# Attention of a float32 network on one core: values of two heads on two column groups of TensorE, softmax in two parts, largest query block first

**Profiler page.** How to read it: one execution, slowest core, us unless ns; L and a number is a source line. 1 busy time by engine, 2 the same in 40 slices (tenths; PEclk the granted TensorE clock), 3 DMA queues, 4 the chain that set the end, 5 groups by cost and what they waited for, 6 DMA issues and landing times.

```text
span 2717.1 us, 28636 instructions
## 1 busy us (share of the span) xinstructions
PE 2629.5 (97%) x9532; PEld 1704.4 (63%) x9532; DVE 1180.2 (43%) x2157; ACT 552.0 (20%) x1170; POOL 83.3 (3%) x117
## 2 busy tenths in 40 slices
PE   7998999999999999999998999999999889999998
PEld 3444444476444447888745888847743448888657
DVE  3046565152111117647275766611500756666313
ACT  2124002021000002213232322200311432222101
POOL 0001000000000001000020000000000100000000
PEclk9999999999999999999999999999999999999999
DMA  3223121226999963222112222223221002222223
GB/s 119 77 70 147 70 77 62 72 99 229 355 335 333 335 229 113 91 88 86 62 55 78 86 88 88 87 78 128 100 75 69 0 24 104 91 85 85 85 101 124
DMA packets 89056, 317.76 MB, mean 117 GB/s; under 512 B 9552, under 2 KB 11600, under 8 KB 88944
## 3 DMA queue, kind: packets, MB, share of 16 engines
q1 hardware_dynamic: 80096, 283.33, 29.4%
q10 hardware_dynamic: 5152, 19.92, 1.8%
q0 software_dynamic: 3728, 13.44, 1.6%
HBM read 294.56 MB, written 22.02 MB: 117 GB/s over the span
## 4 chain that ended last, share of the span: by engine, by line
PE 91%; DVE 5%; ACT 2%; issue 1%; DMA 0%; DVEq 0%; ACTq 0%; POOL 0%; SPq 0%; POOLq 0%
PE bank L567 35%; PE bank L1025 26%; PE bank L837 12%; PE bank L1004 3%; PE bank L1080 2%; PE bank L655 2%; PE bank L1204 2%; ACT R L1294 2%; DVE stat L1720 1%; PE bank L1089 1%; DVE R L1735 1%; PE bank L603 1%; PE bank L677 1%; PE bank L593 1%; PE bank L849 1%
## 5 line engine op out<-in xcount | busy, mean ns | idle before, releaser
L567 PE MATMUL bank<-arena,ring 128*128 128x256 f32 (+2 forms) x1840 | 564.2, 466 | 3.8 <-DVEq L2031 1.6
L567 PEld LDWEIGHTS bank<-arena,ring 128*128 128x128 f32 x1840 | 349.4, 190 | 213.4 <-issue 182.1
L567 PE MATMUL bank<-X,ring 128*128 128x512 f32 x912 | 399.3, 596 | 6.9 <-ACT X L1239 5.8
L837 PE MATMUL bank<-arena 128*128 128x512 f32 x768 | 332.7, 592 | 3.0 <-ACT arena L1440 1.9
L1025 PE MATMUL bank<-SQ,arena 128*128 128x256 f32 x1440 | 330.4, 379 | 0.0
L567 PEld LDWEIGHTS bank<-X,ring 128*128 128x128 f32 x912 | 174.0, 191 | 226.7 <-issue 225.2
L1025 PEld LDWEIGHTS bank<-SQ,arena 128*128 128x128 f32 x1440 | 273.6, 190 | 37.2
L837 PEld LDWEIGHTS bank<-arena 128*128 128x128 f32 x768 | 144.5, 190 | 178.5 <-issue 178.5
L1025 PE MATMUL bank<-X,ring 128*128 128x256 f32 x960 | 227.4, 379 | 0.0
L1025 PEld LDWEIGHTS bank<-X,ring 128*128 128x128 f32 x960 | 182.3, 190 | 25.6 <-issue 0.9
L1025 PE MATMUL bank<-SQ,ring 128*128 128x256 f32 x480 | 113.5, 379 | 0.9 <-DVE R L2345 0.9
(11 more groups left out here) (341 smaller groups left out, 2567.5 us busy)
## 6 DMA issues: line engine op xcount, KB each, us to landing
ring<-w_stream SPq DMA_DIRECT2D x336, 512.0 KB, 3.2
arena<-w_stream SPq DMA_DIRECT2D x192, 512.0 KB, 5.7
y_slots<-X ACTq DMA_DIRECT2D x1, 9216.0 KB, 26.2
y_slots<-arena ACTq DMA_DIRECT2D x16, 512.0 KB, 6.8
X<-x_t SPq DMA_DIRECT2D x2, 1024.0 KB, 8.6
x_tok<-arena ACTq DMA_DIRECT2D x1, 2048.0 KB, 6.6
out_t<-X SPq DMA_DIRECT2D x16, 128.0 KB, 2.2
part<-params SPq DMA_DIRECT2D x1, 824.0 KB, 10.9
```

The source lines that it names most:

```text
L567: mm = pe.matmul(mbank(t)[:, 0:width], w, r, start=(k == 0), stop=(k == len(rhs) - 1))
L837: mm = pe.matmul(bank[t % 4][:, :], w_, ERING[:, at:at + S], start=(k == 0), stop=(k == len(lhs) - 1))
```

**Timings so far.**

| what | value |
|---|---|
| time, median of 3 (range) | 2718.64 us (2717.52 to 2724.18) |
| profiled execution: time, span | 2718.92 us, 2717.1 us |
| busy over the span: PE, DVE, ACT, POOL | 97%, 43%, 20%, 3% |
| chain that ended last: PE, DVE, ACT | 91%, 5%, 2% |
| first attention, 215 to 276 us: busy PE, DVE, ACT | 51.89, 43.75, 26.95 us of 61; granted clock 0.92 |
| last attention, 2118 to 2216 us: busy PE, DVE, ACT | 86.86, 75.64, 47.29 us of 98; granted clock 1.00 |

**Reference program.**

```python
def chunk_causal_attention(q, k, v):                      # first block: 8 heads, 96 + 64 columns
    s = jnp.einsum('bqhd,bkhd->bhqk', qi, k) * scale      # for each block of 128 queries
    mask = key_chunk[None, :] <= q_chunk[:, None]         # chunks of 64
    pr = jax.nn.softmax(jnp.where(mask, s, -jnp.inf), axis=-1)
    return jnp.einsum('bhqk,bkhd->bqhd', pr, v)
...
def fox_mixer(x, w_in, b_f, w_out):                       # third block: 16 heads of 64 columns
    s = jnp.einsum('bhqd,bhkd->bhqk', q_blk, k) * scale + cum_blk[..., None] - cum[:, :, None, :]
    s = jnp.where(key_pos[None, :] <= qpos[:, None], s, -jnp.inf)
    p = jax.nn.softmax(s, axis=-1)
    return jnp.einsum('bhqk,bhkd->bhqd', p, v)
```

**Change tried.** Four things in both attentions. The query blocks are taken from q = 3, the largest, to q = 0. `maxima`, `exps` and `probabilities` work in two parts, q = 3 and 2, then q = 1 and 0: ScalarE may take the exponentials of the first part when its two maxima are scaled, and each part has its own reciprocal. `values` is divided: `transposes` stay one per head, and the products with the values are done once for two heads, one head on columns 0 to 63 and the other on columns 64 to 127 of the same bank, alternating, in two banks by halves of the queries; they come after the scores of the next head, and ScalarE copies two heads' outputs in two copies. `PTS` becomes two buffers. Of the two smaller copies of transposed blocks one goes from VectorE to ScalarE.

```diff
@@ -110,7 +110,7 @@
 SSM = dict(ZS=0, XBC=4096, Y=10240, SUMS=14336, T=18432, BT=18432, XDT=19456, ONE=23568, CB=25616, DT=26640,
            DTV=29712, DTE=30224, ACS=30736, TK=31248)
 FFN = dict(G=0, PAD=11264, T=13320, SUMS=24576, E=28672)
-FOX = dict(QH=0, KH=8192, V=16384, O=20480, PTS=24576, QB=25856, VB=26880, F=27392)
+FOX = dict(QH=0, KH=8192, V=16384, O=20480, PTS=24576, QB=25856, VB=26880, F=27392, PTS2=31488)
 ARENA = 32800
@@ -342,13 +342,21 @@
         ATT = {
             "att": dict(n=HEADS1, K=NOPE + ROPE, QH=ar(_m["QH"], 8), KH=ar(_m["KH"], 8), V=ar(_m["V"], 4, 512),
-                        O=ZB[:, 4:8], PR=R, PTS=arena[:, _m["PTS"]:_m["PTS"] + 1280],
+                        O=ZB[:, 4:8], PR=R, PTS=[arena[:, _m[k]:_m[k] + 1280] for k in ("PTS", "CQ")],
                         QB=ar(_m["QB"], 2), VB=ar(_m["VB"], 8, 64), scale=float((NOPE + ROPE) ** -0.5),
                         mask=cm("mask_mla"), h0=0),
             "fatt": dict(n=FOX_H, K=66, QH=ar(_x["QH"], 16), KH=ar(_x["KH"], 16), V=ar(_x["V"], 4, 1024),
-                         O=ar(_x["O"], 8), PR=R, PTS=arena[:, _x["PTS"]:_x["PTS"] + 1280],
+                         O=ar(_x["O"], 8), PR=R, PTS=[arena[:, _x[k]:_x[k] + 1280] for k in ("PTS", "PTS2")],
                          QB=ar(_x["QB"], 2), VB=ar(_x["VB"], 8, 64), scale=0.125, mask=cm("mask_fox"), h0=HEADS1),
         }
+        def transposed_tile(name, h, n):
+            return A0[name] + 4 * (h - h % 2) + 3 * (h % 2) + n
+        def values_tile(name, h, n):
+            return A0[name] + 4 * (h - h % 2) + 6 + n
         NORMS = {}
         total = dict(centred=0, n=0, scaled=0, squared=0)
@@ -667,45 +675,60 @@
                 K = a["K"]
                 def scores(h, i=None):
-                    per = 4 * 2
                     pe.wait_ge(att_q, lin(i, 2, a["h0"] + h + 1))
...
+                    for n in range(NT):
+                        q, t = NT - 1 - n, T0[name] + 4 * h + n
+                        m_read(pe, t - 4, i, 8)
                         k = a["KH"][0:K, h, 0:(q + 1) * P] if i is None else \
...
-                def values(h, i=None):
-                    per = 4 * 2
+                def transposes(h, i=None):
                     pe.wait_ge(att_prob, lin(i, 8, 4 * (a["h0"] + h + 1)))
-                    t = A0[name] + 4 * h
                     for n, blocks in enumerate((((0, 0), (1, 0), (2, 0), (3, 0)), ((1, 1), (2, 1), (3, 1)),
                                                 ((2, 2), (3, 2), (3, 3)))):
-                        a_read(pe, t + n - 4, i, per)
+                        t = transposed_tile(name, h, n)
+                        a_read(pe, t - 4, i, 8)
                         for m, (q, k) in enumerate(blocks):
-                            tr = pe.transpose(abank(t + n)[:, m * P:(m + 1) * P],
+                            tr = pe.transpose(abank(t)[:, m * P:(m + 1) * P],
                                               a["PR"][:, 4 * (h % 2) + q, k * P:(k + 1) * P], ident)
                         tr.then_inc(a_full, 1)
...
+                def values(h, i=None):
+                    pe.wait_ge(att_v, lin(i, 2, a["h0"] + h + 2))
+                    a_read(pe, transposed_tile(name, h, 2), i, 8)
+                    for n in range(3):
+                        a_read(pe, transposed_tile(name, h + 1, n), i, 8)
+                    for n, blocks in enumerate((((0, 0, 0), (1, 1, 512)),
+                                                ((0, 2, 256), (1, 2, 640), (2, 2, 896), (3, 3, 1152)))):
+                        t = values_tile(name, h, n)
+                        for k, q, at in blocks:
+                            cols = (2 * n + 2 - q) * P
+                            for e in range(2):
+                                mm = pe.matmul(abank(t)[64 * e:64 * e + 64, H - cols:H], a["VB"][:, 4 * e + k, :],
+                                               a["PTS"][e][:, at:at + cols], start=(k == 0), stop=(k == 2 * n + 1))
+                        mm.then_inc(a_full, 1)
+                n = a["n"]
                 scores(0)
-                with pe.Fori(0, a["n"] // 2 - 1) as i:
+                scores(1)
+                transposes(0)
+                scores(2)
+                transposes(1)
+                with pe.Fori(1, n // 2 - 1) as i:
                     scores(1, i)
-                    values(0, i)
+                    values(-2, i)
+                    transposes(0, i)
                     scores(2, i)
...
+                    transposes(1, i)
+                scores(n - 1)
+                values(n - 4)
+                transposes(n - 2)
+                transposes(n - 1)
+                values(n - 2)
             Xr = [X[:, k] for k in range(C8)]
             pe.wait_ge(constants_loaded, 16)
@@ -1282,44 +1305,48 @@
                 a = ATT[name]
                 def exps(h, i=None):
...
+                    for n in range(NT):
+                        if n % 2 == 0:
+                            act.wait_ge(att_nm, lin(i, 4, 2 * (a["h0"] + h) + n // 2 + 1))
+                        if n == 0 and (h >= 2 or i is not None):
+                            a_ready(act, transposed_tile(name, h - 2, 2), i, 8)
+                        q, t = NT - 1 - n, T0[name] + 4 * h + n
                         c = 8 * (h % 2) + q
...
-                def transposed(h, i=None):
-                    t = A0[name] + 4 * h
+                def transposed(h, n, i=None):
+                    t, at, w = transposed_tile(name, h, n), (0, 512, 896)[n], (512, 384, 384)[n]
                     a_ready(act, t, i, 8)
...
+                    act.activation(a["PTS"][h % 2][:, at:at + w], abank(t)[:, 0:w], ACT.Copy).then_inc(a_out[t % 4], 1)
+                def outputs(h, i=None):
+                    for n in range(2):
+                        t = values_tile(name, h, n)
+                        a_ready(act, t, i, 8)
+                        o = a["O"][:, h // 2, HALF[n]] if i is None else one(a["O"][:, bass.ds(i + h // 2, 1), HALF[n]])
+                        act.activation(o, abank(t)[:, 0:H], ACT.Copy).then_inc(a_out[t % 4], 1)
                 def step_of_heads(h, i=None):
-                    transposed(h - 1, i)
+                    transposed(h - 1, 0, i)
                     exps(h, i)
-                    output(h - 1, i)
+                    transposed(h - 1, 2, i)
+                n = a["n"]
                 exps(0)
-                with act.Fori(0, a["n"] // 2 - 1) as i:
+                step_of_heads(1)
+                step_of_heads(2)
+                with act.Fori(1, n // 2 - 1) as i:
+                    outputs(-2, i)
                     step_of_heads(1, i)
                     step_of_heads(2, i)
...
+                outputs(n - 4)
+                step_of_heads(n - 1)
+                transposed(n - 1, 0)
+                transposed(n - 1, 2)
+                outputs(n - 2)
             act.wait_ge(constants_loaded, 16)
             act.wait_ge(loaded, 32)
@@ -1707,52 +1734,58 @@
             def attention(name):
                 a = ATT[name]
...
+                def maxima(h, part, i=None):
+                    for n in (2 * part, 2 * part + 1):
+                        q, t = NT - 1 - n, T0[name] + 4 * h + n
                         m_ready(dve, t, i, 8)
                         dve.tensor_tensor(mbank(t)[:, q * P:(q + 1) * P], mbank(t)[:, q * P:(q + 1) * P],
                                           a["mask"], ALU.add).then_inc(att_masked, 1)
-                    for q in range(NT):
-                        t = T0[name] + 4 * h + q
+                    for n in (2 * part, 2 * part + 1):
+                        q, t = NT - 1 - n, T0[name] + 4 * h + n
                         c = 8 * (h % 2) + q
-                        dve.wait_ge(att_masked, lin(i, 8, 4 * (a["h0"] + h) + q + 1))
+                        dve.wait_ge(att_masked, lin(i, 8, 4 * (a["h0"] + h) + n + 1))
                         dve.tensor_reduce(stat[:, 16 + c:17 + c], mbank(t)[:, 0:(q + 1) * P], AX.X, ALU.max,
                                           negate=True).then_inc(att_max, 1)
...
+                    c = 8 * (h % 2) + 2 - 2 * part
+                    dve.wait_ge(att_max, lin(i, 8, 4 * (a["h0"] + h) + 2 * part + 2))
+                    dve.tensor_scalar(stat[:, c:c + 2], stat[:, 16 + c:18 + c], a["scale"], None, ALU.mult)\
                         .then_inc(att_nm, 1)
...
+                def probabilities(h, part, i=None):
+                    c = 8 * (h % 2) + 6 - 2 * part
+                    for n in (2 * part, 2 * part + 1):
+                        m_read(dve, T0[name] + 4 * h + n, i, 8)
+                    dve.reciprocal(stat[:, 28 + c:30 + c], stat[:, c:c + 2]).then_inc(att_rs, 1)
+                    dve.wait_ge(att_rs, lin(i, 4, 2 * (a["h0"] + h) + part + 1))
+                    for n in (2 * part, 2 * part + 1):
+                        q = NT - 1 - n
                         pr = a["PR"][:, 4 * (h % 2) + q, 0:(q + 1) * P]
```

(107 more changed lines are left out.)

**After the run.** Run time stayed within half a per cent, down by 0.33%.

The kernel takes 2710.68 us (median of 8 runs, 2704.28 to 2716.66) beside 2718.76 us before (8 runs, 2715.27 to 2724.18): 0.9967 of it, 95% interval 0.9953 to 0.9981. It is faster, by 8 us. The prediction had 18.

The account below looks back on a forecast made before the run. A VectorE-ScalarE loop was taken to bound both attentions: 5.36 - 0.55 + 0.36 + 0.3 = 5.5 us, plus 0.3 for values, 5.8 a step; 21 us saved, less 2 to 3 at the ends: 2700.5 us, between 2691 and 2713.

Parts of the forecast that it names:

- prediction of 18 us: Whole kernel: about 18 us less, to 2700.5 us, between 2691 and 2713; faster with chance 0.81.
- a rival with half clock in every step: Both attentions: TensorE, less busy, granted half its clock, +2.3 us in 24 steps, 2774 us; slower with chance 0.07.
- TensorE then has room: Both attentions: TensorE keeps up, as the values of a pair take about 2.2 us instead of 4.4.
- The loop between VectorE and ScalarE: Both attentions: this loop, with no engine full, sets the pace at 6.71 us from head to head.
- the wait of 1.35 us before the reciprocal: Each attention step: VectorE's idle time until the last exponential, 1.35 us, is taken away by the two parts.
- A step of 5.8 us: Each attention step: 5.8 us instead of 6.71, saving 0.9 us, 21 us in 24 steps.
- values that hold up ScalarE: Every second head: values ahead of the transposes, whose copy precedes ScalarE's exponentials; 0.3 us per step allowed.
- The second reciprocal, the second scaling and the shorter runs: VectorE's step: reciprocal and scaling add about 0.18 us each, shorter runs between dependent instructions 0.3 us, a guess.
- Values of two heads in the time of about one: TensorE's values: two 128-column products on two column groups take about one's time, a pair 2.2 us instead of 4.4.
- rows of products that alternate between two column groups: TensorE's profile rows: four records, one product of each head of a pair, start 0.22 us after the four before.
- a second row beside them: TensorE's profile rows: four records of one 512-column float32 product per two heads take 1.13 us.
- A longer end of each attention, 2 to 3 us: End of each attention: a pair's values follow the last transposes, giving back 2 to 3 us.

**Why the prediction of 18 us was wrong.**

**The main cause.** The change shortens a step from 6.71 to 5.80 us at full clock, worth some 22 us in 24 heads, but opens waits of 0.91 and 1.20 us before the scores of the heads, and TensorE's granted clock falls to half (1.2 instead of 2.4 GHz) in stretches of the last attention: 0.83 on average there in the profiled execution, beside 0.94 before. In the steps the values of a pair then take up to 4.0 us instead of 2.3, in the chain; at the start of the attention the scores of a head take 4.6 us instead of 2.4. With the waits in the steps shortened to 0.27 and 0.53 us by repeated transposes, more work and nothing else, the time fell from 2710.68 to 2701.07 us; with the waits at the start of each attention filled too, the clock stayed at 1.00 in both attentions and the time was 2697.79 us. So the lower clock took 9.6 us by the medians, and 12.9 us with the starts of the attentions (6.3 and 9.2 us by the ratios of these runs to the kernel before: 0.9944 and 0.9933 instead of 0.9967). That filling gives the time back is shown; that the length of the waits is what counts is not, as in the first attention the same waits left the clock at 1.00.

The part at the starts isn't all the change's. The kernel before had 13 us at half clock at the start of the last attention, the change 23. How long that stretch lasts isn't fixed by the instructions: with the values of a pair one head after the other, and nothing changed ahead of them in that attention, the third head's scores took 2.44 us instead of 4.60. So a part of the 9.6 us may lie there. In the profiled execution of the change three of the eight pairs of the last attention were stretched in the steps, by 1.6 to 1.7 us each, some 5 us. The 21 us from 2718.76 to 2697.79 us are what the change and the filling give together, beside a kernel that kept its own stretches at half clock.

**The step that failed.** The prediction treated the clock as all or nothing: a rival with half clock in every step and 2774 us, within a chance of 0.07 for slower, and in its sum full clock everywhere, "TensorE then has room". The term for falls in a part of the steps was put at nothing, without a reason; it measured 9.6 us by the medians, 2710.68 us with the room left idle and 2701.07 with it filled. The kernel before had shown the sign: a granted clock of 0.50 for 13 us at the start of its last attention, after two waits of 1.75 and 2.78 us, and 1.00 in its steps, where no wait of TensorE was longer than 0.59 us (TensorE's timeline and windows, before):

```profile
2102.13 3.13 PE L677 MATMUL bank<-arena 66*128 66x128 f32 x8 [1.75 <-POOL arena L2570]
2108.04 4.63 PE L677 MATMUL bank<-arena 66*128 x8 [2.78 <-ACT R L1294]
...
2136.82 1.51 PE L696 MATMUL bank<-arena 128*64 128x384 f32 x6 [0.59 <-DVE arena L1741]
...
2104.00:2117.00 13.00, 10.22 (x23) 5.19 (x22) 7.11 (x23) 4.84 (x17) 0.61 (x1) 0.50 0.00 0
2117.20:2213.00 95.80, 85.64 (x370) 46.70 (x368) 74.58 (x228) 46.69 (x141) 14.39 (x27) 1.00 0.00 0
```

**The loop between VectorE and ScalarE** (the wait of 1.35 us before the reciprocal would go): right in every second step. In the others, where a pair's values stand ahead, a wait of 1.05 us stays. With the two parts joined again by waits alone, VectorE stood idle for 1.7 us and more in every step, and the kernel took 2754.67 us, in part through a still lower clock.

**A step of 5.8 us:** right as a number, by luck, from two errors that cancel. It was put together from 5.5 us of VectorE's work and 0.3 us for values that hold up ScalarE. The traces have 5.00 us where no values stand ahead and 6.60 where they do. The second reciprocal, the second scaling and the shorter runs added 0.2 us together instead of the 0.66 expected (5.36 us less the copy of 0.55 us is 4.81), and the values cost 0.8 us per step.

**Values of two heads in the time of about one** (2.2 us for a pair): right, 2.31 us in the chain. It rested on rows of products that alternate between two column groups; a second row beside them, 1.13 us for four records of 512 columns, was misread, since by the kernel's code those products lie on different rows of the array, not columns. With one head's products after the other's the same work took 3.30 us at full clock, and the whole kernel 2718.17 us, the time before. The Trainium skill says under "TensorE: Matmul & The Clock Gate", "Why this matters for your kernels", that small outputs placed on distinct column groups run concurrently; the trace agrees, with 2.31 us for two heads where one head took 2.35 us before.

**A longer end of each attention, 2 to 3 us:** too much. In the last attention it was 8.6 us before, from the last head's first exponential to the next stage, and 10.0 us in the change, where the clock had fallen; with transposes repeated and full clock 9.0 us, the repeats included.

The same page of the Trainium skill, under "A second HAM failure mode: psum-queue depth-cycling", tells of a kernel in which TensorE "micro-idles between MM groups frequently enough" that its clock goes back and forth between the two levels. The trace of the change agrees: in the steps of the last attention no wait of TensorE was longer than 1.2 us, and the clock fell in some pairs and held in others with the same work.

What was not tried: the two parts without the pairing of the values, the order of the query blocks alone, the copy moved to ScalarE alone, and the filling in the kernel before.

**What to carry to other kernels.**

When a change frees TensorE inside a loop that another engine paces, its new waits can have a price, as the 9.6 us here: read the granted clock of that stretch before and after, not only the busy share. If the clock falls there, try idempotent matmuls (a bank written again with the same numbers) just where TensorE would wait, and see that the loop's period stays what it was, as the 11.6 us per pair did here. Price a pair's joint work where it stands in the program order: ahead of what the pacing engines wait for, it lengthens every second step, here from 5.00 to 6.60 us.

**What was not expected of the hardware.**

In the last attention the clock went with TensorE's waits rather than with how long its work took. With waits of 0.91 and 1.20 us per pair of heads it was 0.83 of full clock with values of 2.3 us, and 0.82 with values of 3.3 us; with waits of 0.27 and 0.53 us it was 0.95, and 0.99 after the first climb; with waits up to 2.42 us it was 0.76. It is no rule: in the first attention waits of 0.91 to 1.26 us left the clock at 1.00. And the time of a run goes with its clock: the kernel with unfilled waits lay between 2704.28 and 2716.66 us in eight runs at clocks of 0.980 to 0.986, the one with the transposes repeated between 2699.73 and 2702.5 us in five, at 0.987 to 0.989.
